# Folding the squares of attention and gating outputs on VectorE for half of the blocks

## The diff under test

For the first two blocks of each tile, a new VectorE step `fold` stands last in the slot of `sq`. It adds the four 128-column groups of each half's squares into one, in two instructions (256 columns of each half, then 128), and `st` then is one matmul of 256 columns where it was eight of 128. It waits for both halves of ScalarE's squares. The last two blocks keep their eight matmuls. The `gm` step of the last two blocks of a tile stands one to three slots later than before.

```diff
 BLOCKS = {
-    0: [LAG, LAG, LAG | {"M": 9, "PV": 11, "sq": 13, "st": 14, "ap": 15},
-        LAG | {"X": 5, "N": 5, "gm": 6, "T": 8, "M": 10, "PV": 12, "sq": 14, "st": 15, "ap": 16}],
-    1: [LAG, LAG, LAG, LAG | {"M": 9, "PV": 11, "sq": 12, "st": 13, "ap": 14}],
+    0: [LAG, LAG, LAG | {"gm": 8, "M": 9, "PV": 11, "sq": 13, "st": 14, "ap": 15},
+        LAG | {"X": 5, "N": 5, "gm": 9, "T": 8, "M": 10, "PV": 12, "sq": 14, "st": 15, "ap": 16}],
+    1: [LAG, LAG, LAG | {"gm": 7}, LAG | {"gm": 7, "M": 9, "PV": 11, "sq": 12, "st": 13, "ap": 14}],
 }
...
+def FOLDED(n):
+    return n % 4 < 2
...
-    return slots
+    return [[s for s in slot if s[0] != "fold"] + [s for s in slot if s[0] == "fold" and FOLDED(s[1])] for slot in slots]
...
-            if key[0] == "y":
+            if key[0] == "y" and FOLDED(key[1]):
+                s = SQ_SLOT[key, 0]
+                pe.wait_ge(d_f1, NO["fold", key[1]])
+                m = pe.h.matmul(pq[:, 0:256].rearrange("p (a t) -> p a t", a=2), ones_sb[:, :],
+                                sq_sb[:, s:s + 2, 0:128], start=True, stop=True)
+                last = True
+            elif key[0] == "y":
...
+        def fold(step):
+            key, i = ("y", step[1]), NO[step]
+            s = SQ_SLOT[key, 0]
+            assert SQ_SLOT[key, 1] == s + 1
+            dve.wait_ge(*SQ_DONE[key, 1])
+            dve.h.tensor_tensor(sq_sb[:, s:s + 2, 0:256], sq_sb[:, s:s + 2, 0:256], sq_sb[:, s:s + 2, 256:512],
+                                ALU.add).then_inc(d_f2, 1)
+            dve.wait_ge(d_f2, i)
+            dve.h.tensor_tensor(sq_sb[:, s:s + 2, 0:128], sq_sb[:, s:s + 2, 0:128], sq_sb[:, s:s + 2, 128:256],
+                                ALU.add).then_inc(d_f1, 1)
```

More of the change, by code:

```diff
@@ L64, in attention @@
                            ("PV", ("PV", n)), ("sq", ("sq", ("y", n), 0)), ("sq", ("sq", ("y", n), 1)),
-                           ("st", ("st", ("y", n), 0)), ("st", ("rs", ("y", n))), ("ap", ("ap", ("y", n)))):
+                           ("sq", ("fold", n)), ("st", ("st", ("y", n), 0)), ("st", ("rs", ("y", n))), ("ap", ("ap", ("y", n)))):
             slots[at[name]].append(step)
+def FOLDED(n):
+    return n % 4 < 2
 def QUARTERED(key):
@@ L331, in build_program @@
     d_yg, d_wo, d_far, d_sq, d_sk = [semaphore(n) for n in ("d_yg", "d_wo", "d_far", "d_sq", "d_sk")]
+    d_f2, d_f1 = [semaphore(n) for n in ("d_f2", "d_f1")]
     g_pn, g_yg, g_ap = [semaphore(n) for n in ("g_pn", "g_yg", "g_ap")]
@@ L1226, in program_dve @@
         do = {"sq": sq, "ap": ap, "up": up, "dn": dn, "bp": bp, "v": v, "z": z, "ln": ln, "C": shifted, "N": summed,
-              "M": masked, "gm": gm, "wo": wo}
+              "M": masked, "gm": gm, "fold": fold, "wo": wo}
         dve.h.memset(brow_sb[:, :], 0.0).then_inc(d_con, 1)
```

## The program it belongs to

```python
x = x + 0.5 * swiglu(rmsnorm(x, ffn1_norm_g), ...)           # D_MODEL 1024, D_FF 2816
h = rmsnorm(x, mix_norm_g)
q, k, v, zg = split(h @ w_in + b_in)
y_attn = sliding_window_sink_attention(q, k, v, sinks)       # 512 wide, blocks of 128 positions
y_gmlp = chunked_spatial_gating(gelu(zg), ...)               # 512 wide, chunks of 128 positions
y = concatenate([rmsnorm(y_attn, attn_out_norm_g),           # two norms, each over 512 features
                 rmsnorm(y_gmlp, gmlp_out_norm_g)])
x = x + (y @ w_out + b_out)
x = x + 0.5 * swiglu(rmsnorm(x, ffn2_norm_g), ...)
return rmsnorm(x, final_norm_g)
```

## The kernel as it stood

| what | value |
|---|---|
| median time (3 runs, 1185.92 to 1187.13) | 1186.26 us |
| profiled execution: its time, its span | 1185.35 us, 1183.6 us |
| spans of the 8 cores | 1180.7 to 1183.6 us |
| PE busy | 1155.5 us (98%) |
| DVE busy | 519.4 us (44%) |
| ACT busy | 403.9 us (34%) |
| POOL busy | 189.0 us (16%) |
| granted TensorE clock, by core | 0.994 to 0.997 |
| matmuls and weight loads (PE, PEld) | 6527, 6617 |
| chain that ended last, share of PE, DVE, POOL | 87%, 5%, 2% |

### One profiled run, no edit

How to read it: one execution, slowest core, us unless ns; L and a number is a source line. 1 busy time by engine, 2 the same in 40 slices (tenths; PEclk the granted TensorE clock), 3 DMA queues, 4 the chain that set the end, 5 groups by cost and what they waited for, 6 DMA issues and landing times.

```text
span 1183.6 us, 18056 instructions; the slowest of 8 cores (1180.7 to 1183.6 us)
## 1 busy us (share of the span) xinstructions
PE 1155.5 (98%) x6527; PEld 578.3 (49%) x6617; DVE 519.4 (44%) x911; ACT 403.9 (34%) x553; POOL 189.0 (16%) x217
## 2 busy tenths in 40 slices
PE   6999999999999999999999999999999999999997
PEld 4566666665544444444444444444444444444444
DVE  3422332244446563366643365632758421332336
ACT  3311011142355622458132555324481223112114
POOL 0020000000102431025301023411243000000000
PEclk8999999999999999999999999999999999999999
DMA  8598434344455638655447456376545344754654
GB/s 173 114 165 188 88 59 71 67 80 72 78 93 99 95 63 134 116 83 94 92 81 116 73 96 105 66 123 113 89 84 91 70 72 72 141 94 90 105 100 143
DMA packets 55205, 116.81 MB, mean 99 GB/s; under 512 B 21152, under 2 KB 27728, under 8 KB 55120
## 3 DMA queue, kind: packets, MB, share of 16 engines
q0 software_dynamic: 23648, 90.58, 45.8%
q1 hardware_dynamic: 30272, 24.51, 8.5%
q10 hardware_dynamic: 1200, 0.56, 0.2%
HBM read 193.60 MB, written 8.41 MB: 171 GB/s over the span
## 4 chain that ended last, share of the span: by engine, by line
PE 87%; DVE 5%; issue 2%; DMA 2%; POOL 2%; ACT 1%; SPq 0%; DVEq 0%; ACTq 0%; POOLq 0%
PE psf L709 25%; PE psf L713 25%; PE psf L733 20%; PE ps_m L915 5%; PE ps_m L836 2%; PE ps_m L859 2%; PE ps_m L848 2%; DVE hm_sb L1091 1%; DMA x_sb<-xT 1%; DVE pc_sb L1201 1%; POOL qu_sb L617 1%; DVE x_sb L1121 1%; DMA wf_sb<-wdn 1%; PE ps_m L770 1%; PE ps_m L875 1%
## 5 line engine op out<-in xcount | busy, mean ns | idle before, releaser
L713 PE MATMUL psf<-h_sb,wf_sb 128*128 128x512 bf16 (+1 forms) x1444 | 322.4, 364 | 0.9
L709 PE MATMUL psf<-h_sb,wf_sb 128*128 128x512 bf16 (+1 forms) x1432 | 320.0, 364 | 3.1 <-issue 1.9
L733 PE MATMUL psf<-a_sb,wf_sb 128*128 128x512 bf16 (+2 forms) x1586 | 310.5, 353 | 2.1 <-DMA wf_sb<-wdn 0.7
L1112 DVE TENSOR_TENSOR a_sb<-silu_sb,psf 128x512 bf16<-128x512 bf16 (+1 forms) x198 | 127.0, 642 | 403.0 <-PE psf L713 302.2
L1001 ACT ACTIVATE silu_sb<-psf 128x512 bf16<-128x512 f32 (+1 forms) x198 | 110.9, 561 | 390.5 <-PE psf L709 383.1
L733 PEld LDWEIGHTS psf<-a_sb,wf_sb 128*128 128x128 bf16 x1606 | 152.7, 98 | 148.6 <-issue 3.1
L713 PEld LDWEIGHTS psf<-h_sb,wf_sb 128*128 128x128 bf16 x1464 | 143.2, 98 | 151.0
L709 PEld LDWEIGHTS psf<-h_sb,wf_sb 128*128 128x128 bf16 x1464 | 140.1, 98 | 145.9 <-issue 3.6
L1121 DVE SCALAR_TENSOR_TENSOR x_sb<-psf,x_sb 128x512 f32<-128x512 f32 (+2 forms) x152 | 90.1, 603 | 132.5 <-PE psf L733 125.9
L592 POOL DMA_DIRECT2D wf_sb<-wup x84 | 45.1, 537 | 534.6 <-PE psf L713 338.3
L1001 ACT ACT_TABLE_LOAD x44 | 56.5, 1283 | 70.0 <-PE psf L709 69.6
(11 more groups left out here) (106 smaller groups left out, 796.2 us busy)
## 6 DMA issues: line engine op xcount, KB each, us to landing
wf_sb<-wup POOLq DMA_DIRECT2D x84, 512.0 KB, 5.7
wf_sb<-wdn POOLq DMA_DIRECT2D x31, 704.0 KB, 8.0
wm_sb<-win POOLq DMA_DIRECT2D x24, 512.0 KB, 7.6
wm_sb<-wout POOLq DMA_DIRECT2D x16, 512.0 KB, 5.9
outT<-x_sb SPq DMA_DIRECT2D x24, 256.0 KB, 4.8
x_sb<-xT SPq DMA_DIRECT2D x2, 2048.0 KB, 20.4
x_sb<-xT SPq DMA_DIRECT2D x8, 384.0 KB, 12.7
rs_sb<-row SPq DMA_DIRECT2D x12, 256.0 KB, 4.2
```

The costliest lines, as they stand in the source:

```text
L709: m = pe.h.matmul(pg[:, 0:n], w[:, 0, d, :], h_sb[:, d, c0:c0 + n], start=d == 0, stop=d == 7)
L713: m = pe.h.matmul(pu[:, 0:n], w[:, 1, d, :], h_sb[:, d, c0:c0 + n], start=d == 0, stop=d == 7)
L733: m = pe.h.matmul(po[:, 0:n], w[:, l, k * 128:(k + 1) * 128], a_sb[:, l, c0:c0 + n], start=l == 0, stop=l == 10)
L1112: dve.h.tensor_tensor(a_sb[:, lf % 11, c0:c0 + n], silu_sb[:, g % 2, 0:n], BANK["up", g][:, 0:n], ALU.mult).then_inc(d_a, 1)
```

## Measured

Change in run time: +1.3%.

The changed kernel takes 1201.74 us (median) beside 1186.26 us for the kernel before, a ratio of 1.0129 with a 95% interval of 1.0118 to 1.0141. It is 1.3% slower, some 15 us. All times and ratios are of the fast runs alone, as in the others the cores of one die or of both ran longer at a lower granted clock.

A forecast was written before the change was run, and what follows sets the result against it. TensorE was taken to bound the kernel; folding's saving and added waits came near zero per pass, and about 1 us returned from later gating, a gain of about 1 us: 1185.3 us, range 1182.0 to 1188.8.

The forecast's parts named there:

- TensorE bounds this stretch: Where the change acts, TensorE runs nearly without gaps and VectorE has time to spare; only TensorE's issues and waits move the end.
- The 1 us that was forecast for it: Later gating removes VectorE's wait for GpSimd (2.77 us at one place); TensorE waited little for it, about 1 us returns.
- The saving of 0.34 us for each folded block: At `st`, one 256-column matmul takes about a quarter of the eight matmuls' 0.46 us; eight folded blocks save 2.7 us.
- The first block's wait: In a tile's first block the fold queues behind the next block's gating; `st` waits 0.4 us, which eats the saving.
- some 0.7 us with the waits between: Price of the fold ahead of `st`: additions of 512 and 256 elements at about 0.32 and 0.16 us, plus waits.
- -0.7 + 0.7: Sum per pass: second block of the first tile 0.7 us worse, the other tile's saving whole; near zero over all.
- The strongest slower way: VectorE backlog holds up the fold at all first-tile blocks, each costing TensorE 1 us or more, later banks and scaling late: 1189 us.

## Review

### Why the prediction was wrong

Forecast was 1185.3 us, within 1182.0 to 1188.8; measured were 1201.74, beside 1186.26 before.

The main cause of the measured outcome: at the second block of each tile the fold's second addition runs on VectorE beside GpSimd's scaling of the block before. It then takes 2.24 us in place of 0.29, and TensorE, which needs the folded squares for its next matmul, waits 3.9 us for them in the first tile of a pass and 1.8 us in the second. With 18 of these 32 waits (four on each of eight cores) TensorE's clock falls to 0.50, 1.2 GHz, for 3 us and more. Holding GpSimd's scaling back until the additions were done, with nothing else changed, gave 0.29 us for every such addition, no half clock behind them, and 1189.5 us: some 12 of the 15 us came back. The wait in the second tile went wholly, that in the first fell to 1.82 us, so that 2.1 of its 3.9 us were the blocked addition and the rest the fold's place behind VectorE's other work.

The Trainium skill, page SBUF — State Buffer, section Who interferes with whom, states that a VectorE instruction with two inputs in SBUF contends with a GpSimd instruction that reads SBUF. The same section of the Trainium skill calls the pair of ports that the two engines share an exclusive lock, and says that issue order decides which of them blocks. The trace agrees: the addition started 0.24 us behind the product, took 2.24 us and ended 0.14 us after it, where it takes 0.29 us without it. The same section of the Trainium skill states that `tensor_reduce` on trn2 never contends. The trace agrees: a fold by one such reduction took 1.87 to 1.92 us in all eight places, product beside it or not. The Trainium skill, page TensorE: Matmul & The Clock Gate, section What's actually happening, names two states of TensorE's clock, 1.2 GHz when idle and 2.4 GHz when busy; the granted 0.50 behind the waits agrees.

Point by point:

- That TensorE bounds this stretch, and only its issues and waits count, was right. 27 us of VectorE's waiting for GpSimd went away with the later gating, and with that part alone the kernel took 1185.62 us beside 1186.74 (ratio 0.998 to 1.0002). The 1 us that was forecast for it is of that size, but not clear of the noise.
- The saving of 0.34 us for each folded block was too large. The eight matmuls held the next group back by 0.44 us (384.05 to 384.49 in the kernel before, first fence), the one by 0.23 us (382.59 to 382.82 after, second fence): 0.21 us for each block, 1.7 us in all, not 2.7. A quarter of the columns did not take a quarter of the time.

```profile
384.05 0.61 PE L751 MATMUL ps_m<-sq_sb,ones_sb 128*128 128x128 bf16 x8
...
384.49 1.89 PE L709 MATMUL psf<-h_sb,wf_sb 128*128 128x512 bf16 x8
```

```profile
382.59 0.27 PE L754 MATMUL ps_m<-sq_sb,ones_sb 128*128 128x256 bf16 x1 [0.52 <-DVE sq_sb L1237]
...
382.82 1.89 PE L714 MATMUL psf<-h_sb,wf_sb 128*128 128x512 bf16 x8
```

- The first block's wait, forecast at 0.4 us, is 0.52. The additions alone took 0.42 and 0.29 us where 0.32 and 0.16 had been forecast in proportion to the columns. With 0.68 us for 1024 columns, 0.42 for 512 and 0.29 for 256, about 0.16 us of each is there whatever the columns (an estimate from these three). With only first blocks folded the kernel took 1189.16 us, ratio 1.0016: a small loss in place of none.
- The step that failed is the price of the fold's two additions in the second blocks: "some 0.7 us with the waits between". It was scaled from a masking product of 0.64 us, one that ran with nothing on GpSimd beside it. By that price the matmul on the squares would start about 1 us later in the first tile of a pass, a wait of 1.56 us where there had been 0.52, and on time in the other tile. It waited 3.9 and 1.8 us, as the second addition alone took 2.24 us beside GpSimd's product. With that product held back the waits were 1.82 us and none: all but some 0.3 us of the forecast's error in these waits is the overlap with GpSimd.
- The sum per pass, "-0.7 + 0.7", does not follow from its terms. A first block was put at nothing and the other tile's second block at 0.34 us, so a pass loses about 0.4 us, and the forecast would have been some 0.7 us later, still in its range.
- The strongest slower way, a VectorE backlog at all blocks of a pass's first tile at 1 us or more each, exists in part: 1.82 us of wait at each of the two second blocks with GpSimd held back, but 0.52 us at the first blocks. That its 1189 us is near the 1189.5 us measured so is luck. It is the smaller part of the loss.
- No half clock was reckoned with. On the slowest core, one such group of 11 matmuls took 4.15 us in place of 2.55. With the second blocks' matmul on the squares moved one or two slots later, and the additions still blocked (2.25 us), no wait and no half clock were left at these blocks, and the kernel took 1187.54 us beside 1186.74 (ratio 0.9999 to 1.0022): the loss runs through TensorE's wait.

The trace of the kernel before held the warning. The same masking product from which the fold was priced, its durations over the span (min/median/max, ns), and one place where it runs beside GpSimd:

```profile
L1201 DVE TENSOR_TENSOR pc_sb<-pc_sb,tri_sb x32: 677/684/2841, 375.6 to 893.9; 128x1024 bf16<-128x1024 bf16 x32
```

```profile
418.38 1.89 POOL L613 TENSOR_TENSOR yr_sb<-yr_sb,small_sb 128x1024 f32<-128x1024 f32 x1 [2.74 <-ACT rs_sb L993]
418.67 4.92 DVE L1201 TENSOR_TENSOR pc_sb<-pc_sb,tri_sb 128x1024 bf16<-128x1024 bf16 x2
420.41 2.62 POOL L617 TENSOR_TENSOR qu_sb<-yr_sb,rs_sb 128x1024 bf16<-128x1024 f32 x1
...
423.73 0.41 PE L890 MATMUL ps_m<-pc_sb,v_sb 128*64 128x512 bf16 x2 [0.84 <-DVE pc_sb L1201]
```

Two products that take 1.28 us when alone take 4.92 us here, and TensorE waits 0.84 us. On the page of the profile the line's mean stands at 1017 ns, beside the median of 684 ns above: a mean that far above the median asks what ran beside the longest of them.

### What to carry to other kernels

Before a short VectorE instruction with two SBUF inputs is put in front of a matmul, look in the timeline for what GpSimd runs in that stretch, and price the instruction by the row where the two meet, not by the free one. A fold that saves TensorE 0.21 us is worth it only where its result is ready without a wait, so the consumer goes a slot or two later, or the GpSimd work goes behind. Neither made this kernel faster than it was before: the two took 1187.54 us beside 1186.74 and 1189.5 beside 1186.1. A wait of TensorE costs more than its length when the clock falls behind it (about 1.6 us more for one group here).

### What the runs showed of the hardware

- The clock did not fall alike on all cores after like waits: after 1.80 us at the second block of a pass's second tile it fell to 0.50 on the core with a span of 1200.6 us, and not on the one with 1196.0 us. Over the eight cores the half clock came with 15 of 16 waits of 3.8 to 4.0 us and with 3 of 16 waits of 1.65 to 1.81 us; with the fold by one reduction it came with 13 of 16 waits of 2.8 to 3.3 us.
- The second addition ended 0.14 and 0.15 us after GpSimd's product at the two places shown, and only the addition grew: the product took 2.34 us beside it and 2.36 us where it was held back behind the additions.
- A reduction of 1024 bf16 values to 256, reading four values that lie 128 columns apart, took 1.87 us, though one of 1032 adjoining f32 values took 1.22 us. That the spacing is the reason was not tried apart.
